# One-hot turned by bf16 matmuls, slot gates from a six-column matmul

## Chip, cores and metric

One NeuronCore of one Trainium2 chip runs the whole program. The metric is the device time of one execution in microseconds. Time before: 1403.58 us, the median of three runs (1403.2 to 1406.02).

## The reference, cut to what matters

Two layers on 256 tokens of width 1024 in fp32. Each layer is a sequence mixer (mLSTM and RG-LRU in the first, S5 and gated linear attention in the second), a layer norm, a mixture of experts, and a layer norm. The change lies in the mixture of experts alone:

```python
scores = sigmoid(xt @ router_w)                 # 256 tokens x 64 experts
idx    = top 8 experts of a token, from its 4 best groups of 8
wts    = scores[idx] / sum(scores[idx]) * 2.5   # the combine weights
for each expert e, for the tokens b_tok that chose it, with weights b_w:
    xb = xt[b_tok]
    h  = silu(xb @ w_gate[e]) * (xb @ w_up[e])  # 1024 -> 256
    y += scatter((h @ w_down[e]) * b_w)         # 256 -> 1024
out = y + shared expert
```

So every expert's three matrices (1 MB each, 64 experts, two layers) have to be read once, and tokens have to be gathered to the experts' slots and scattered back.

## The kernel before

Four stages run one after the other: mix0, moe0, mix1, moe1. Five engines have a program each, ordered among themselves by counted semaphores. There is no planner; the order on each engine is the order of the code.

**An expert stage.** The router scores all tokens, VectorE (DVE) finds each token's eight experts (`dve_route`), their combine weights `cw` [128 tokens, 2 token tiles, 64 experts] and, by matmuls of the chosen mask with a triangle of ones, the rank of each token within its expert. An expert has 64 slots (`CAP`) in a pass; tokens past that would take further passes (`npass`, one here). Experts run in pairs, 128 slots side by side, 32 pairs a layer; two pairs make a group of four, for which the weights have four places in SBUF (`ew`). The loop in `pe_moe` (L960) takes eight experts a turn, two groups (`v`) of two pairs (`u`).

**The one-hot.** For a group, DVE compares the ranks with the slot numbers (`select`, L1622) and so writes `onehot`, [128 tokens, 2 tiles, 4 experts, 64 slots] of ones and noughts in fp32r. For each pair it multiplies the pair's half by the combine weights into `gated` (`weigh`, L1629). The gather (L927) multiplies the tokens, split in a high and a low part (`h_top`, `h_low`), by `onehot`: 16 matmuls a pair. The scatter (L908) needs the one-hot the other way round, slots on partitions, and each slot's weight as a column. For that TensorE (PE) transposes `gated` in two fp32 transposes into bank 6 (`turn_gates`, L917). From the bank DVE sums each row over all tokens, which gives the slot's weight `slot_gate` (L1636), and compares with nought, which gives `onehotT` (L1637), both in `turned`.

**PE's order in one pair** (lines of the profile): 32 gate and up matmuls (L974), 8 scatter matmuls of the pair before (L908), 2 transposes of the hidden tile (L985), the turn of the next pair's `gated` (L917), 16 gather matmuls for the group after (L927), 16 down matmuls (L1001). A matmul of plain fp32 counts as two instructions, a transpose and an fp32r matmul as one. Before the loop one turn stands ahead of the first gather. A PE instruction in the trace is a weight load (PEld) and a matmul (PE); the names read out<-moving,stationary.

**The other engines in one pair.** ScalarE (ACT) computes silu (L1178), copies the low half of the gather out of its bank (L1167) and scales half of the down output by `slot_gate` (L1181). DVE selects (first pair of a group), weighs, makes the product (L1667), copies the turned hidden tile (L1670), runs `turned`, copies the high half of the gather (L1643) and scales the rest of the output (L1675 to L1682). SyncE issues all DMAs: a pair's next gate and up weights when PE has read the old ones (L280), its down weights when the down matmuls are done (L360). They are needed two pairs later.

Of the kernel before, what the change touches and what calls it, by code (L numbers as in the profile page):

```python
# [7 lines left out]
BF16 = mybir.dt.bfloat16  # L8
FR = mybir.dt.float32r
I32 = mybir.dt.int32  # L10
ALU = mybir.AluOpType
ACT = mybir.ActivationFunctionType
AX = mybir.AxisListType
# [72 lines left out]
def build(nc, A, out, stages=("mix0", "moe0", "mix1", "moe1")):  # L86
    ctx = ExitStack()
    with ctx:
# [3 lines left out]
        def sb(name, shape, dt=F32):  # L92
            return ctx.enter_context(nc.sbuf_tensor(name, shape, dt))
# [4 lines left out]
        def sems(prefix, names):  # L98
# [30 lines left out]
        slot_gate = sb("slot_gate", [P, 2])  # L129
        xg = sb("gathered_xT", [P, KC, 2 * CAP])  # L130
        sg = sb("silu_gate", [P, DE])
        hslot = sb("hidden", [P, DE])
# [51 lines left out]
        MO = [sems(f"moe{l}_", "router_in tA tD hT_a hT_d rank_next sh_gu sh_silu sh_hidden scores_psum scores "  # L184
                   "chosen rank_psum npass gather_lo gather_hi onehot gated pt_full pt_ready "
                   "xg_lo xg_hi gu_full silu hidden ht_full ht_ready y_lo_full y_hi_full y_lo y_hi "
# [684 lines left out]
        def pe_moe(pe, l):  # L871
# [41 lines left out]

            def turn_gates(par):

                for t in range(TT):
                    last = nc.tensor.transpose(bank[6][:, t * P:(t + 1) * P],  # L917
                                               gated[:, par, t, :, :].rearrange("p a s -> p (a s)"), ident[:, :])
                last.then_inc(m["pt_full"], 1)
# [24 lines left out]
            pe.wait_ge(m["low_part"], TT)  # L944
            pe.wait_ge(m["gated"], 1)
            turn_gates(0)
            gather(0)

# [10 lines left out]
            with pe.Fori(0, npass) as ps:  # L959
                with pe.Fori(0, NE // (2 * NSLOT)) as it:  # L960
                    for v in range(2):
                        for u in range(2):
# [26 lines left out]

                            pe.wait_ge(m["gated"], n + 2)  # L990
                            turn_gates(1 - u)
                            pe.wait_ge(m["onehot"], g + 2)
# [543 lines left out]
        def dve_route(dve, l, chain):  # L1536
# [48 lines left out]
            chain.link(last)  # L1585
            chain.link(nc.vector.tensor_copy(cw[:, :, NE:NE + NSLOT], cw[:, :, 0:NSLOT]))

            dve.wait_ge(m["rank_psum"], 1)
# [16 lines left out]
        def dve_moe(dve, l, chain):  # L1605
# [13 lines left out]

            def select(e):  # L1620

                nc.vector.tensor_tensor(onehot[:, :, :, :], slots,  # L1622
                                        rank[:, :, bass.ds(e, NSLOT)].unsqueeze(3).broadcast_to([P, TT, NSLOT, CAP]),
                                        ALU.is_equal).then_inc(m["onehot"], 1)

            def weigh(u, e, selected):

                dve.wait_ge(m["onehot"], selected)
                nc.vector.tensor_tensor(gated[:, u, :, :, :], onehot[:, :, 2 * u:2 * u + 2, :],  # L1629
                                        cw[:, :, bass.ds(e, 2)].unsqueeze(3).broadcast_to([P, TT, 2, CAP]),  # L1630
                                        ALU.mult).then_inc(m["gated"], 1)

            def turned(par, n):
                dve.wait_ge(m["pt_full"], n)

                nc.vector.tensor_reduce(slot_gate[:, par:par + 1], bank[6][:, 0:TT * P], AX.X, ALU.add)  # L1636
                nc.vector.tensor_scalar(onehotT[:, par, :, :], bank[6][:, 0:TT * P].rearrange("p (t s) -> p t s", t=TT),  # L1637
                                        0.0, None, ALU.not_equal).then_inc(m["pt_ready"], 1)

# [5 lines left out]

            select(0)
            weigh(0, 0, 1)
            weigh(1, 2, 1)
            dve.wait_ge(m["sh_silu"], 1)
# [6 lines left out]
            with dve.Fori(0, npass) as ps:  # L1656
                with dve.Fori(0, NE // (2 * NSLOT)) as it:
                    for v in range(2):
                        for u in range(2):
# [3 lines left out]
                            if u == 0:  # L1663
                                select(e)
                            weigh(u, e + 2 * u, g + 2)
                            dve.wait_ge(m["silu"], n + 1)
# [98 lines left out]
```

## Time and profile before

| what | value |
|---|---|
| median of three runs | 1403.58 us |
| the profiled execution, its time | 1401.56 us |
| its span | 1399.8 us |
| PE busy | 1310.8 us (94%) |
| PE weight loads busy | 702.6 us (50%) |
| DVE busy | 583.4 us (42%) |
| ACT busy | 192.4 us (14%) |
| DMA, share of 16 engines (queue 1) | 78.9% |
| mean granted TensorE clock | 0.96 |

The span is the time from the first to the last instruction; the execution's own time is 1.8 us longer. Busy times are sums over instructions of an engine that overlap with those of others. Matmuls are pipelined, so a matmul's length in the trace is longer than the time it holds PE: what it holds is read from the start of one to the start of the next. A row of the timeline may merge several instructions (x2): its length then reaches from the first one's start to the last one's end.

### The profile page before, as it was taken

The numbers are of one execution on the slowest core, as the hardware profiler recorded it, in microseconds if no ns is written. First come the engines' busy times: TensorE is split into PE (matmuls) and PEld (weight loads), VectorE is DVE, ScalarE is ACT, GpSimd is POOL, SyncE is SP. The second block draws the span as 40 slices with busy tenths as digits, with TensorE's granted clock in tenths as the row PEclk, the third lists the DMA queues.
The fourth block names the chain that finished last, engine by engine and source line by source line (L and its number), as shares of the span: only waits on it lengthen the run. The fifth ranks groups of instructions, "written<-read, shape, count | busy, mean of one in ns | idle before, by whom it ended". The sixth has DMA issues, their size and how long they took to land. (4 is left out here: it accounts for less than half of the span.)

```text
span 1399.8 us, 16270 instructions
## 1 busy us (share of the span) xinstructions
PE 1310.8 (94%) x6284; PEld 702.6 (50%) x6284; DVE 583.4 (42%) x1143; ACT 192.4 (14%) x317; POOL 135.1 (10%) x121
## 2 busy tenths in 40 slices
PE   7999899999999999999667778999999999999995
PEld 5864655445454454454543443845445445454452
DVE  4244523333333333233888953423323333333335
ACT  3130201111111111111120121201111111111011
POOL 1000100000000000000877720100000000000000
PEclk9999899999999999999887879899999999999998
DMA  5535839999999999996311017679999999999991
GB/s 181 175 120 209 370 154 405 422 421 422 422 421 423 421 422 421 422 423 256 100 61 60 30 63 289 287 318 419 422 422 422 421 422 423 421 422 423 421 422 47
DMA packets 75547, 448.87 MB, mean 321 GB/s; under 512 B 9456, under 2 KB 10496, under 8 KB 25600
## 3 DMA queue, kind: packets, MB, share of 16 engines
q1 hardware_dynamic: 75520, 448.52, 78.9%
q8 instruction: 16, 0.26, 0.1%
q14 instruction: 11, 0.09, 0.0%
HBM read 447.44 MB, written 1.05 MB: 320 GB/s over the span
## 5 line engine op out<-in xcount | busy, mean ns | idle before, releaser
L1001 PE MATMUL bank<-expert_weights,hiddenT 128*64 128x512 f32 x1024 | 233.8, 598 | 0.0
L974 PE MATMUL bank<-expert_weights,hT 128*64 128x512 f32 x1024 | 225.3, 592 | 0.0
L974 PE MATMUL bank<-expert_weights,weight_ring 128*64 128x512 f32 x1024 | 225.2, 592 | 0.0
L1667 DVE TENSOR_TENSOR hidden<-silu_gate,bank 128x256 f32<-128x256 f32 x64 | 27.0, 421 | 333.3 <-ACT silu_gate L1178 333.3
L974 PEld LDWEIGHTS bank<-expert_weights,hT 128*64 128x64 f32 x1024 | 73.4, 137 | 146.5 <-issue 146.5
L974 PEld LDWEIGHTS bank<-expert_weights,weight_ring 128*64 128x64 f32 x1024 | 73.6, 137 | 146.2 <-issue 146.2
L927 PE MATMUL bank<-onehot_r,h_top 128*128 128x256 f32 x544 | 134.2, 289 | 0.0
L927 PE MATMUL bank<-onehot_r,h_low 128*128 128x256 f32 x544 | 127.3, 277 | 0.0
L1001 PEld LDWEIGHTS bank<-expert_weights,hiddenT 128*64 128x64 f32 x1024 | 67.8, 136 | 117.7 <-issue 109.6
L908 PE MATMUL bank<-y_top,onehotT_r 128*128 128x512 f32 x264 | 110.8, 420 | 3.1 <-DVE y_low L1682 3.1
L908 PE MATMUL bank<-y_low,onehotT_r 128*128 128x512 f32 x264 | 104.5, 396 | 0.0
L927 PEld LDWEIGHTS bank<-onehot_r,h_low 128*128 128x128 f32 x544 | 102.5, 188 | 0.5 <-issue 0.5
L927 PEld LDWEIGHTS bank<-onehot_r,h_top 128*128 128x128 f32 x544 | 102.3, 188 | 0.5 <-issue 0.5
L573 PE MATMUL bank<-hT,weight_ring 128*128 128x256 f32 x384 | 85.6, 384 | 0.5 <-PE bank L573 0.3
L908 PEld LDWEIGHTS bank<-y_top,onehotT_r 128*128 128x128 f32 x264 | 49.4, 187 | 65.3 <-issue 51.9
L1178 ACT ACTIVATE silu_gate<-bank 128x256 f32<-128x256 f32 x64 | 24.6, 385 | 404.7 <-PE bank L974 404.7
L573 PEld LDWEIGHTS bank<-hT,weight_ring 128*128 128x128 f32 x384 | 73.4, 193 | 12.7 <-issue 2.7
L1675 DVE TENSOR_SCALAR y_top<-bank,slot_gate 128x512 fp32r<-128x512 f32 x64 | 48.1, 751 | 75.9 <-PE bank L1001 75.9
L1181 ACT ACTIVATE y_top<-bank,slot_gate 128x512 fp32r<-128x512 f32 x64 | 44.0, 688 | 250.5 <-PE bank L1001 250.5
L1682 DVE SCALAR_TENSOR_TENSOR y_low<-bank,slot_gate,y_top 128x512 fp32r<-128x512 f32 x64 | 48.0, 751 | 57.6 <-ACT y_top L1181 57.6
L1670 DVE COPY hiddenT<-bank 128x256 f32<-128x256 f32 x64 | 27.2, 425 | 92.1 <-PE bank L985 92.1
L583 PE MATMUL bank<-weight_ring,hT 128*128 128x512 f32 x128 | 59.9, 625 | 0.0
(311 smaller groups left out, 1236.2 us busy)
## 6 DMA issues: line engine op xcount, KB each, us to landing
expert_weights<-in_exp_w_gate SPq DMA_DIRECT2D x128, 1024.0 KB, 11.0
expert_weights<-in_exp_w_up SPq DMA_DIRECT2D x128, 1024.0 KB, 13.1
expert_weights<-in_exp_w_down SPq DMA_DIRECT2D x128, 1024.0 KB, 12.4
weight_ring<-in_w_in_even SPq DMA_DIRECT2D x6, 2048.0 KB, 10.3
weight_ring<-in_w_out SPq DMA_DIRECT2D x4, 2048.0 KB, 7.5
weight_ring<-in_w_in_odd SPq DMA_DIRECT2D x4, 2048.0 KB, 9.9
ln_w<-in_ln_w SPq DMA_DIRECT2D x4, 512.0 KB, 13.1
ln_b<-in_ln_b SPq DMA_DIRECT2D x4, 512.0 KB, 14.0
```

Source lines behind the costliest of these rows:

```text
L573: last = nc.tensor.matmul(B.tile(f"{name}{i}")[:, a * SEQ:(a + 1) * SEQ], w[:, c, (2 * i + a) * P:(2 * i + a + 1) * P], hT[:, c, :], start ...
L583: last = nc.tensor.matmul(B.tile(f"{name}{t}")[:, :], hT[:, c, t * P:(t + 1) * P], w[:, c, :], start=(c == 0), stop=(c == KC - 1))
L908: last = nc.tensor.matmul(bank[2 * t + n][:, :], onehotT[:, par, t, :], part[:, n * 512:(n + 1) * 512], start=False, stop=(done and part i ...
L927: last = nc.tensor.matmul(bank[4 + k // 2][:, (k % 2) * SEQ:(k % 2 + 1) * SEQ], part[:, t, c, :], onehot[:, t, :, :].rearrange("p a s -> p ...
L974: last = nc.tensor.matmul(bank[6][a * CAP:(a + 1) * CAP, :].rearrange("p (w f) -> p w f", w=2), xq[:, c, s0:s0 + CAP], ew_gu(2 * u + a, c) ...
L1001: last = nc.tensor.matmul(bank[b][a * CAP:(a + 1) * CAP, :], hm[:, j, a * CAP:(a + 1) * CAP], ew_d(2 * u + a)[:, j, half * 512:(half + 1) ...
L1178: nc.scalar.activation(sg[:, :], bank[6][:, 0:DE], ACT.Silu).then_inc(m["silu"], 1)
L1181: nc.scalar.activation(y_top[:, 512:1024], bank[5][:, :], ACT.Copy, scale=slot_gate[:, u:u + 1])\
L1667: nc.vector.tensor_tensor(hslot[:, :], sg[:, :], bank[6][:, DE:2 * DE], ALU.mult)\
L1670: nc.vector.tensor_copy(hm[:, :, :], bank[7][:, 0:JE * P].rearrange("p (j s) -> p j s", j=JE))\
L1675: nc.vector.tensor_scalar(y_top[:, 0:512], bank[4][:, :], slot_gate[:, u:u + 1], None, ALU.mult)\
L1682: nc.vector.scalar_tensor_tensor(out=y_low[:, 512:1024], in0=bank[5][:, :], scalar=slot_gate[:, u:u + 1], in1=y_top[:, 512:1024], op0=ALU. ...
```

## The change

`gated` and its multiplications are gone. After each `select`, DVE copies the one-hot of four experts to bf16 (`flat_onehot`, two buffers `v`) and signals `flat`. PE's `turn` runs two plain bf16 matmuls with the pair's 128 one-hot columns as stationary and a bf16 identity (128 columns) as moving operand, which writes the turned one-hot to bank 6, and then two more with the same stationary blocks and six moving columns, accumulated over the two token tiles: the combine weights of the pair's two experts in three bf16 parts (`gate_part`). DVE adds the three parts with two reductions over 64 partitions each, and copies the turned one-hot out of the bank. `dve_route` gains the splitting of `cw` into three bf16 parts and a bf16 copy of the identity. The new tiles lie in the room of `xg`, which holds something only while the second mixer starts.

```diff
--- before.py
+++ after.py
@@ -128,6 +128,10 @@
         onehotT = nc.alloc_sbuf_tensor_at("onehotT_r", [P, 2, TT, P], FR, offset=onehotT_at)
         slot_gate = sb("slot_gate", [P, 2])
         xg = sb("gathered_xT", [P, KC, 2 * CAP])
+        turn_room = xg[:, :, :].rearrange("p c s -> p (c s)").bitcast(BF16)
+        flat_onehot = turn_room[:, 0:2 * TT * NSLOT * CAP].rearrange("p (v t a s) -> p v t a s", v=2, t=TT, a=NSLOT)
+        ident_b = turn_room[:, 1024:1024 + P]
+        gate_part = turn_room[:, 1152:1152 + TT * 3 * (NE + NSLOT)].rearrange("p (t i e) -> p t i e", t=TT, i=3)
         sg = sb("silu_gate", [P, DE])
         hslot = sb("hidden", [P, DE])
         hm = sb("hiddenT", [P, JE, P])
@@ -182,7 +186,7 @@
                  "ln_stats ln_std")
         LN = [sems(f"ln{k}_", "params") for k in range(4)]
         MO = [sems(f"moe{l}_", "router_in tA tD hT_a hT_d rank_next sh_gu sh_silu sh_hidden scores_psum scores "
-                   "chosen rank_psum npass gather_lo gather_hi onehot gated pt_full pt_ready "
+                   "chosen rank_psum npass gather_lo gather_hi onehot flat pt_full pt_ready "
                    "xg_lo xg_hi gu_full silu hidden ht_full ht_ready y_lo_full y_hi_full y_lo y_hi "
                    "acc_full top_parts low_part y_parts") for l in range(2)]
         M0 = sems("m0_", "params full done_a done_d splus rows em xc lam_exp log_a a_t gain root "
@@ -911,11 +915,15 @@
                     if done:
                         last.then_inc(m["acc_full"], 1)
 
-            def turn_gates(par):
+            def turn(v, pair, e):
 
                 for t in range(TT):
-                    last = nc.tensor.transpose(bank[6][:, t * P:(t + 1) * P],
-                                               gated[:, par, t, :, :].rearrange("p a s -> p (a s)"), ident[:, :])
+                    w = flat_onehot[:, v, t, 2 * pair:2 * pair + 2, :].rearrange("p a s -> p (a s)")
+                    nc.tensor.matmul(bank[6][:, t * P:(t + 1) * P], w, ident_b, start=True, stop=True)
+                for t in range(TT):
+                    w = flat_onehot[:, v, t, 2 * pair:2 * pair + 2, :].rearrange("p a s -> p (a s)")
+                    last = nc.tensor.matmul(bank[6][:, 2 * P:2 * P + 6].rearrange("p (i a) -> p i a", i=3), w,
+                                            gate_part[:, t, :, bass.ds(e, 2)], start=(t == 0), stop=(t == TT - 1))
                 last.then_inc(m["pt_full"], 1)
 
             def gather(half):
@@ -942,8 +950,8 @@
                 return last
 
             pe.wait_ge(m["low_part"], TT)
-            pe.wait_ge(m["gated"], 1)
-            turn_gates(0)
+            pe.wait_ge(m["flat"], 1)
+            turn(0, 0, 0)
             gather(0)
 
             ring_arrived(pe, f"sh_d{l}")
@@ -987,8 +995,8 @@
                                                            ident[:, :])
                             last.then_inc(m["ht_full"], 1)
 
-                            pe.wait_ge(m["gated"], n + 2)
-                            turn_gates(1 - u)
+                            pe.wait_ge(m["flat"], g + 1 + u)
+                            turn(v ^ u, 1 - u, (it * 4 + 2 * v + u) * 2 + 2)
                             pe.wait_ge(m["onehot"], g + 2)
                             gather(u)
                             pe.wait_ge(m["ht_ready"], n + 1)
@@ -1584,6 +1592,14 @@
                                                ALU.mult, ALU.mult)
             chain.link(last)
             chain.link(nc.vector.tensor_copy(cw[:, :, NE:NE + NSLOT], cw[:, :, 0:NSLOT]))
+            for i in range(2):
+                chain.link(nc.vector.tensor_copy(gate_part[:, :, i, :], cw[:, :, :]))
+                last = nc.vector.tensor_tensor(gate_part[:, :, 2, :] if i else cw[:, :, :], cw[:, :, :],
+                                               gate_part[:, :, i, :], ALU.subtract)
+                if i == 0:
+                    chain.link(last)
+            last = nc.vector.tensor_copy(ident_b, ident[:, :])
+            chain.link(last)
 
             dve.wait_ge(m["rank_psum"], 1)
 
@@ -1617,25 +1633,24 @@
             npass = dve.value_load(npass_i[0:1, 0:1], min_val=1, max_val=MAX_PASS)
             slots = iota[:, :].unsqueeze(1).unsqueeze(1).broadcast_to([P, TT, NSLOT, CAP])
 
-            def select(e):
+            def select(v, e, n):
 
                 nc.vector.tensor_tensor(onehot[:, :, :, :], slots,
                                         rank[:, :, bass.ds(e, NSLOT)].unsqueeze(3).broadcast_to([P, TT, NSLOT, CAP]),
                                         ALU.is_equal).then_inc(m["onehot"], 1)
-
-            def weigh(u, e, selected):
-
-                dve.wait_ge(m["onehot"], selected)
-                nc.vector.tensor_tensor(gated[:, u, :, :, :], onehot[:, :, 2 * u:2 * u + 2, :],
-                                        cw[:, :, bass.ds(e, 2)].unsqueeze(3).broadcast_to([P, TT, 2, CAP]),
-                                        ALU.mult).then_inc(m["gated"], 1)
+                dve.wait_ge(m["onehot"], n)
+                nc.vector.tensor_copy(flat_onehot[:, v, :, :, :], onehot[:, :, :, :]).then_inc(m["flat"], 1)
 
             def turned(par, n):
                 dve.wait_ge(m["pt_full"], n)
 
-                nc.vector.tensor_reduce(slot_gate[:, par:par + 1], bank[6][:, 0:TT * P], AX.X, ALU.add)
-                nc.vector.tensor_scalar(onehotT[:, par, :, :], bank[6][:, 0:TT * P].rearrange("p (t s) -> p t s", t=TT),
-                                        0.0, None, ALU.not_equal).then_inc(m["pt_ready"], 1)
+                for a in range(2):
+                    lo = a * CAP
+                    nc.vector.tensor_reduce(slot_gate[lo:lo + CAP, par:par + 1],
+                                            bank[6][lo:lo + CAP, 2 * P:2 * P + 6].rearrange("p (i a) -> p a i", i=3)[:, a, :],
+                                            AX.X, ALU.add)
+                nc.vector.tensor_copy(onehotT[:, par, :, :], bank[6][:, 0:TT * P].rearrange("p (t s) -> p t s", t=TT))\
+                  .then_inc(m["pt_ready"], 1)
 
             def gathered(v, half, n):
                 dve.wait_ge(m["gather_hi"], n)
@@ -1643,9 +1658,7 @@
                 nc.vector.tensor_copy(quad_tokens(l, v)[:, c:c + 2, :], bank[5][:, :].rearrange("p (c s) -> p c s", c=2))\
                   .then_inc(m["xg_hi"], 1)
 
-            select(0)
-            weigh(0, 0, 1)
-            weigh(1, 2, 1)
+            select(0, 0, 1)
             dve.wait_ge(m["sh_silu"], 1)
             dve.wait_ge(m["sh_gu"], 2)
             nc.vector.tensor_tensor(shid[l], sh_silu[l], bank[1][:, :].rearrange("p (j t) -> p j t", j=JE), ALU.mult)\
@@ -1661,8 +1674,7 @@
                             g = ps * (NE // NSLOT) + it * 2 + v
                             e = it * 2 * NSLOT + NSLOT * v + NSLOT
                             if u == 0:
-                                select(e)
-                            weigh(u, e + 2 * u, g + 2)
+                                select(1 - v, e, g + 2)
                             dve.wait_ge(m["silu"], n + 1)
                             nc.vector.tensor_tensor(hslot[:, :], sg[:, :], bank[6][:, DE:2 * DE], ALU.mult)\
                               .then_inc(m["hidden"], 1)
```

## Rows read from the trace of the kernel before

**Rows 1.** The stretches of both expert loops: us, busy of each engine, clock, DMA.

```profile
200.00:600.00 400.00, 400.00 (x2058) 195.15 (x2056) 138.69 (x257) 44.82 (x81) 0.00 (x0) 1.00 1.01 420
...
950.00:1350.00 400.00, 400.00 (x2057) 195.18 (x2058) 138.87 (x257) 44.82 (x81) 0.00 (x0) 1.00 1.01 422
```

**Rows 2.** The chain of waits, second expert loop: start, us, what.

```profile
968.43 6.87 PE bank L974 x32
...
983.22 6.87 PE bank L974 x32
```

**Rows 3.** DMA issues early and late in the first loop: last column us to landing.

```profile
expert_weights<-in_exp_w_up SPq DMA_DIRECT2D x4, 1024.0 KB, 12.1
...
expert_weights<-in_exp_w_up SPq DMA_DIRECT2D x4, 1024.0 KB, 15.4
```

**Rows 4.** The timeline of one pair of the first loop: start, us, what.

```profile
402.88 0.42 DVE L1667 TENSOR_TENSOR hidden<-silu_gate,bank 128x256 f32<-128x256 f32 x1 [4.66 <-ACT silu_gate L1178]
...
404.03 0.38 SPq L281 DMA_DIRECT2D expert_weights<-in_exp_w_up  x1
...
404.43 0.26 PEld L917 LDWEIGHTS bank<-ident,gated_onehot 128*128 128x128 f32 x2
404.54 0.38 PE L917 MATMUL bank<-ident,gated_onehot 128*128 128x128 f32 x2
...
404.89 0.28 PE L927 MATMUL bank<-onehot_r,h_low 128*128 128x256 f32 x1
...
405.08 0.41 DVE L1636 TENSOR_REDUCE slot_gate<-bank 128x1 f32<-128x256 f32 x1
...
406.48 0.28 PE L927 MATMUL bank<-onehot_r,h_low 128*128 128x256 f32 x1
...
406.79 0.69 DVE L1643 COPY hT<-bank 128x512 f32<-128x512 f32 x1 [0.96 <-PE bank L927]
...
410.17 7.04 PE L974 MATMUL bank<-expert_weights,weight_ring 128*64 128x512 f32 x32
```

**Rows 5.** Weight loads by line and form, whole span: busy us, mean ns.

```profile
L927 PEld LDWEIGHTS bank<-onehot_r,h_low 128*128 128x128 f32 x544 | 102.5, 188 | 0.5 <-issue 0.5
...
L917 PEld LDWEIGHTS bank<-ident,gated_onehot 128*128 128x128 f32 x132 | 17.0, 144 | 0.2
...
L648 PEld LDWEIGHTS bank<-ident,gate_rows 4*128 4x128 f32 x4 | 0.3, 136 | 0.7 <-issue 0.7
...
L898 PEld LDWEIGHTS bank<-chosen,ones 128*1 128x1 f32 x4 | 0.2, 81 | 0.1
```

**Rows 6.** The timeline of the first mixer's small transposes.

```profile
61.24 0.32 PEld L648 LDWEIGHTS bank<-ident,gate_rows 4*128 4x128 f32 x4 [0.68 <-issue]
```

**Rows 7.** PE's timeline while the ranks are computed, first expert stage.

```profile
169.49 0.39 PE L896 MATMUL bank<-chosen,ones 128*128 128x64 f32 x2
169.71 0.39 PE L897 MATMUL bank<-chosen,upper_strict 128*128 128x64 f32 x2
170.03 0.27 PE L898 MATMUL bank<-chosen,ones 128*1 128x64 f32 x2
170.14 0.28 PE L899 MATMUL bank<-chosen,ones 128*1 128x64 f32 x2
```

**Rows 8.** Register and branch operations of PE's sequencer in one pair of pairs.

```profile
L992 PEldq ALU_OP  x1: 32/32/32, 403.4 to 403.4; - x1
...
L960 PEldq COMPARE_BRANCH  x1: 207/207/207, 422.4 to 422.4; - x1
```

**Rows 9.** The timeline of the routing in both layers.

```profile
170.52 0.21 DVE L1590 TENSOR_REDUCE cnt<-bank 1x1 f32<-1x64 f32 x1 [2.53 <-PE bank L899]
...
175.23 0.76 DVE L1629 TENSOR_TENSOR gated_onehot<-onehot_r,combine_w 128x256 f32<-128x256 f32 x2
...
177.36 0.38 PE L917 MATMUL bank<-ident,gated_onehot 128*128 128x128 f32 x2
...
891.26 0.21 DVE L1590 TENSOR_REDUCE cnt<-bank 1x1 f32<-1x64 f32 x1 [2.00 <-PE bank L899]
```

## The prediction, made before the changed kernel was run

> **What bounds the kernel now.** I began with the stretches of the span. Both expert loops (200 to 600 and 950 to 1350 us) show PE busy 400 of 400 us at granted clock 1.00, DVE at 35%, ACT at 11%, and the DMA engines at a share of 1.01 with 420 to 422 GB/s [rows 1]. So two resources look full, and the change touches only one. To decide between them I read the chain of waits: in the loop it never leaves PE, and it repeats with a period of 14.78 us (L974 starts at 968.43 and 983.22) [rows 2]. A repeat that exact, with no DMA in the chain, is PE's own pace.
>
> What the DMA does behind it is seen in the time from issue to landing: for the `w_up` transfers 12.1 us early in the first loop and 15.4 us at its end [rows 3]. It grows by 3.3 us over about 26 pairs, 0.13 us a pair, so the queue is slower than PE by that much and lives on a lead. The lead is large: the last `w_up` transfer of a pair of slots is issued at 404.03, and the next pair to use these slots starts one period after the one at 410.17, at 424.95, which is 20.9 us later [rows 4]. Against 15.4 us at the loop's end about 5 us are left. Any PE time saved up to 5 us over a loop (0.16 us a pair) is kept, and any PE time added lands in full. The same holds on the other side of PE: DVE idles 4.66 us before L1667 [rows 4]. Everything is therefore decided by how many nanoseconds the changed instructions take on PE, times 66: 32 pairs in each of two loops and one turn ahead of each (132 transposes of `gated_onehot`, two a turn [rows 5]).
>
> **What goes.** Two fp32 transposes a turn. From the first of them (404.54) to the second gather matmul (404.89) are 0.35 us; one gather matmul is 0.114 us (404.89 to 406.48 in 14 steps), so the two transposes hold PE for 0.236 us [rows 4]. The weight load of the first gather matmul passes beside the second transpose in this time.
>
> **What comes on PE.** Four pairs of load and matmul, all with a 128-column bf16 stationary block: two with 128 moving columns, two with 6. No bf16 operand occurs in the trace, so each price is bounded by neighbours.
> - Load of 128 columns, short kind. The four transposes of L648 have 128 stationary and only 4 moving columns, which is the shape of the gate matmul. Their loads are 136 ns each [rows 5] and four span 0.32 us: (0.32-0.136)/3 = 0.061 us from one to the next [rows 6]. The transposes of L917 load in 144 ns as well [rows 5].
> - Load of 128 columns, long kind. Plain fp32 and fp32r loads take 188 ns against 81 ns for one column [rows 5]: 0.107 us for 128 columns.
> - Matmul of 128 columns at one column a cycle: half of a gather matmul's 256, 0.057 us.
> - Matmul of 6 columns: between nothing and the 0.055 us that one with 64 takes (two in 170.03 to 170.14) [rows 7].
>
> I take the short load for bf16: the row of the same shape shows it, and that half the bytes a column don't load slower than these is my assumption. Then three of the four pairs end one every 0.061 us. The fourth is different: the load of the first gather matmul (long, 0.107 us) starts when the last gate matmul starts, as loads here start with the matmul before them (the turn's first load at 404.43 stands 0.11 us, one transpose, ahead of its first matmul at 404.54 [rows 4]), and six columns hide none of it. Sum of a turn: 3 x 0.061 + 0.107 = 0.290 us, against 0.236: **+0.054 us, times 66 = +3.6 us**. Of what was won by halving the transposes' work, the two extra loads and the uncovered load take more than all.
>
> **The sequencer.** The gate matmuls address `gate_part` by a register on PE, which adds a few register operations before them. DVE releases `hidden` at 402.88+0.42 = 403.30, PE's sequencer is at L992, already past the turn, at 403.4 [rows 8], and the first load of the turn only runs at 404.43 [rows 4]: 1.0 us of lead. Register operations there take 0.03 to 0.21 us [rows 8]; two to four of them, an estimate, are 0.1 to 0.8 us, hidden by the scatter matmuls. With the cover gone each would cost its own length times 64. The new wait on `flat` stands where that on `gated` stood; behind it queue the turn, the gather and L1001. It is met early: the one-hot of the next group is written in the first of a group's two pairs and turned first in the second.
>
> **DVE.** Per group of four experts two multiplications of 0.4 us go [rows 9] and one copy of 512 elements comes, at most the 0.69 us that such a copy out of a bank takes [rows 4]; after PE, a reduction and a comparison of 0.41 us each become two small reductions (0.21 us, by L1590) and a copy of at most 0.42 [rows 4, 9]. The gathered copy waits for PE until 406.79 in any case [rows 4]. Nought, from both sides. In the routing, five new operations, at most 0.4 us each by the multiplication of L1629, make at most 2.0 us, and they stand in front of a wait on PE of 2.53 us (2.00 in the second layer) [rows 9]. Without this cover they could come through as 2.0 us a layer less the 1.4 us by which the first one-hot (ready at 175.99) is ahead of PE's turn at 177.36, 0.6 us. Nought again. In the mix stages nothing is edited.
>
> **The sum.** The profiled execution took 1401.6 us (span 1399.8), the three runs a median of 1403.6. 1401.6+3.6 = 1405.2 on the first footing, 1403.6+3.6 = 1407.2 on the second; I forecast **1407** for the median. What a measurement can tell from no change is 0.2%, 2.8 us.
>
> The Trainium skill ("TensorE: Matmul & The Clock Gate", LDWEIGHTS) puts a load at its columns over 1.2 GHz, 107 ns for 128 whatever the type. Rows 5 agree for the plain fp32r load, and rows 6 disagree for the transposes' (61 ns); by that rule bf16 costs what rival C costs. The same page (Weight-path perf modes) says that 128 columns of a type other than fp32 get a fast load; by that it is rival B, and no row here shows such a load. "Perfetto Trace Analysis" (Transposes) says that transposing should use the transpose and not a plain matmul, which speaks against the edit, while a plain bf16 matmul of this size is in no row here.
>
> **Rivals.**
> - A, the forecast, +3.6 us; its own range is +2 to +5.5 us (0.03 to 0.08 us a turn), 1405.5 to 1409. Chance 0.42, a fifth of which lies under 2.8 us.
> - B, bf16 loads are so short that they vanish behind the matmuls. A turn is 2 x 0.057, 0.03 for the gate pair (the middle of its bounds) and the uncovered 0.107: 0.251 us, +0.015, +1 us, 1404.6. For it: fewer bytes. Against: the short loads of L648 follow each other at 61 ns and no faster [rows 6]. Chance 0.26.
> - C, bf16 loads are of the long kind, like every load here that isn't a transpose's. Four times 0.107 is 0.428 us, +0.192, +12.7 us, 1416.3. For it: every load of 128 columns for a plain matmul in the rows takes it [rows 5]. Against: those are all four-byte types. Chance 0.17.
> - D, on the other side: loads as in B, and the gather's first load is also hidden, because a load may start before the matmul ahead of it. 2 x 0.057 + 2 x 0.03 = 0.174 us, -0.062, **-4.1 us**, 1399.5. It decides from 0.236 us a turn downwards. Against it: no load in the trace starts earlier than the matmul ahead of it. Chance 0.10.
> - E, changing the kind of operand drains the array, as changing the width does: the two matmuls of L897, behind which the stationary width goes from 128 columns to 1, hold PE for 0.32 us (169.71 to 170.03), the two of L896 before them for 0.22 [rows 7]: 0.10 us for one change. Two such changes a turn are +0.2 us on top of A, +13, about 1420; a sequencer that falls behind looks alike. Against it: fp32r to transposes to fp32r shows none. Chance 0.05.
>
> **How the numbers follow.** Faster is D: 0.10. Within 0.2% are B and the low fifth of A: 0.26+0.09 = 0.35. Slower is the rest: 0.33+0.17+0.05 = 0.55. The range runs from 1402.5 (B's lower side) to 1417 (C); it leaves out D and E, 0.15.
>
> **What would show it.** In the changed profile: bf16 loads of about 140 ns (A), near 100 (B) or 188 (C); from the first bf16 matmul to the second gather matmul 0.40 us (A), 0.36 (B), 0.54 (C), against 0.35; the first gather matmul about 0.11 us later behind the last gate matmul than the pairs ahead of it are apart; a period of 14.84 us instead of 14.78; DVE's share a little lower with no effect; and landing times that grow by less over the loop. The prediction is wrong if the period falls, if a wait on `flat` holds PE, or if register operations stand in front of a late load.

## The result, and the profile after

The changed kernel takes **1411.18 us** (median of 7 runs, 1408.28 to 1412.66), beside 1403.86 us for the kernel before on the same chip (7 runs, 1401.83 to 1406.52). The ratio is 1.0048, with a 95% interval of 1.0034 to 1.0061: slower, by 4.8 to 8.6 us. The forecast was slower by 3.4 us. The sign held, and the time lies in the stated range, but above 1409 us, where the forecast's own part of that range (rival A) ended. The size did not hold: part of it is traced to two terms of the sum below, and why the larger of them arises stays open.

The page of the changed kernel begins so (engines, busy time, instructions):

```profile
span 1410.9 us, 16656 instructions
PE 1323.4 (94%) x6416; PEld 709.3 (50%) x6416; DVE 572.4 (41%) x1185; ACT 192.3 (14%) x317; POOL 134.5 (10%) x121
```

PE has 132 instructions more, two for each of 66 turns, and DVE is busy 11 us less. The stretches of its two expert loops, with the columns of [rows 1]:

```profile
200.00:600.00 400.00, 400.00 (x2101) 195.98 (x2102) 133.11 (x269) 44.62 (x81) 0.00 (x0) 1.00 1.01 419
960.00:1360.00 400.00, 400.00 (x2100) 195.95 (x2096) 132.42 (x268) 44.79 (x81) 0.00 (x0) 1.00 1.01 422
```

PE is still busy all the time at granted clock 1.00, and the DMA engines are as full as before. DVE fell by 5.6 us in the first loop's stretch, and this bought nothing: its idle time ahead of the product, 4.66 us in [rows 4], became 4.75.

```profile
408.48 0.42 DVE L1679 TENSOR_TENSOR hidden<-silu_gate,bank 128x256 f32<-128x256 f32 x1 [4.75 <-ACT silu_gate L1186]
```

The chain of waits in the second loop, to be held against [rows 2] (start, us, what; one pair and the start of the next):

```profile
962.04 6.87 PE bank L982 x32
968.91 2.07 PE bank L912 x8
970.98 0.23 PE bank L993 x2
971.21 0.11 PE bank L922 x2
971.32 0.03 PE bank L925 x2
971.35 1.99 PE bank L935 x16
973.34 3.58 PE bank L1009 x16
976.92 6.87 PE bank L982 x32
```

The same view of the kernel before:

```profile
975.30 2.06 PE bank L908 x8
977.36 0.23 PE bank L985 x2
977.59 0.22 PE bank L917 x2
977.80 1.83 PE bank L927 x16
979.63 3.58 PE bank L1001 x16
```

The period is 14.88 us instead of 14.79 (983.22 less 968.43 in [rows 2]). Gate and up matmuls (6.87), hidden tile (0.23) and down matmuls (3.58) are what they were, and the scatter (2.07 instead of 2.06) nearly so. The turn itself fell from 0.22 to 0.14, and the **gather, in which nothing was edited, rose from 1.83 to 1.99**. That 0.16 us is two things, as the timeline of one pair shows:

```profile
410.15 0.27 PE L922 MATMUL bank<-gathered_xT 128*128 128x128 bf16 x2
410.26 0.20 PE L925 MATMUL bank<-gathered_xT 128*128 x2
410.31 0.36 PE L935 MATMUL bank<-onehot_r,h_top 128*128 128x256 f32 x1
410.51 0.28 PE L935 MATMUL bank<-onehot_r,h_low 128*128 128x256 f32 x1
...
412.16 0.28 PE L935 MATMUL bank<-onehot_r,h_low 128*128 128x256 f32 x1
```

First, the last six-column matmul starts at 410.288 by the nanosecond starts (the row merges two), and the second gather matmul 0.226 us after it. One gather step of that is 0.114, and 0.112 remain for a matmul whose like takes 0.028 us: the gather's first weight load starts with it, at 410.29, and little covers the load. In the kernel before, the last transpose stands 0.235 us ahead of the second gather matmul, but it holds PE for 0.109 us itself, so the load costs next to nothing there.

```profile
410.29 0.19 PEld L935 LDWEIGHTS bank<-onehot_r,h_top 128*128 128x128 f32 x1
```

(The 0.20 us between the first two gather matmuls' records is no sign of this: it is 0.21 in the kernel before as well, and 0.20 to 0.21 in the loops of every kernel below.) Second, from the second gather matmul to the last one are 1.65 us for 14 steps, 0.1179 us each, where [rows 4] have 1.59 us, 0.1136 each. By the start times of the instructions, which the trace keeps to the nanosecond, a pair splits so (us):

| kernel | period | from first turn matmul to second gather matmul | a gather step |
|---|---|---|---|
| before | 14.787 | 0.344 | 0.1137 |
| after | 14.880 | 0.365 | 0.1178 |
| difference | +0.093 | +0.021 | 14 x 0.0041 = +0.058 |

The remaining 0.014 us is in the eight scatter matmuls, unedited too (0.010: single steps of theirs take 0.234 us instead of 0.229), and in the step from the gather to the down matmuls (0.004). Between the first pairs' start and the last one's a loop takes 461.25 us instead of 458.44, +2.81. Over both loops that is 5.6 us.

The two profiled executions lie 11.1 us apart, more than that, because they also differ ahead of the first loop. The turn that precedes it starts at 181.8 us, against 177.36 in [rows 9]. Most of this is not the change's: a second execution of the changed kernel runs its first gather at 177.67 us instead of 181.94, and against it the first profile is 2.1 us late at 18.5 us already, at granted clock 1.00, and 3.9 us at 83 us, ahead of everything edited. Why is not known. The granted clock differs as well: over 145 to 175 us, which holds the whole stretch at the lower of its two levels, 1.2 GHz, its mean is 0.72 after and 0.77 before, 16.8 us at that level instead of 13.8. Both kernels start the first gather early in some executions and late in others: over the eleven later profiles anywhere from 177.3 to 182.0 us, with no order by kernel. The changed kernel's second execution, with its first gather at 177.67 against 177.50 before, can be compared stage by stage: span 1406.6 against 1399.8 us, of which the loops are 2.9 and 2.8, the stretch between them 0.8, and the rest 0.3.

### The profile page after: what moved, and what is told of

Same layout as the page of the kernel before. It is cut to its first block and busy times, and to the rows that moved or that the text cites. A ratio compares the mean times of both kernels' runs of the same rounds, so it can differ in the third digit from the quotient of the medians.

```text
span 1410.9 us, 16656 instructions
## 1 busy us (share of the span) xinstructions
PE 1323.4 (94%) x6416; PEld 709.3 (50%) x6416; DVE 572.4 (41%) x1185; ACT 192.3 (14%) x317; POOL 134.5 (10%) x121
## 5 line engine op out<-in xcount | busy, mean ns | idle before, releaser
L935 PE MATMUL bank<-onehot_r,h_top 128*128 128x256 f32 x544 | 137.4, 292 | 0.0
L935 PE MATMUL bank<-onehot_r,h_low 128*128 128x256 f32 x544 | 131.0, 281 | 0.0
```

Source lines behind the costliest of these rows:

```text
L935: last = nc.tensor.matmul(bank[4 + k // 2][:, (k % 2) * SEQ:(k % 2 + 1) * SEQ], part[:, t, c, :], onehot[:, t, :, :].rearrange("p a s -> p ...
```

## The experiments

Nine other kernels ran, and the kernel before and the changed one once more each, in three groups (1, 2, 5, 6; 3, 4, 7, 8; 9 to 11). Each group was timed beside the kernel before on its own chip. The edits are shown in outline. Where only one execution was measured, its time says little, as executions of one kernel lie up to 5 us apart, and the trace's periods are the evidence.

**1. The turn ahead of the hidden tile's transposes.** Does the uncovered load vanish if transposes follow the turn, and is it the bf16 operand or the small matmul that costs?

```diff
-   hidden transposes (L993)
-   pe.wait_ge(m["flat"], g + 1 + u)
-   turn(v ^ u, 1 - u, ...)
+   pe.wait_ge(m["flat"], g + 1 + u)
+   turn(v ^ u, 1 - u, ...)
+   hidden transposes (now L995)
```

> The changed kernel with the turn moved ahead of the two hidden transposes; nothing else differs. The changed kernel's pair takes 14.88 us against 14.787 before: 0.020 of it up to the second gather matmul, 0.06 in the gather, whose matmuls stand 0.1178 us apart instead of 0.1137. Theory 1 (the load of the first gather matmul is uncovered behind the six-column matmul, and an uncovered load there also puts the gather into its slower step): both go, the step is 0.1137, from the first matmul after the scatter to the second gather matmul 0.535 us instead of 0.592 (0.570 before), the pair 14.75 us, 2 us below the kernel before. Rival 2 (the slower step has to do with the bf16 operands or the code, not with what stands right ahead of the gather): the step stays 0.118, the pair 14.82, 2 us above the kernel before.

Measured: 1407.53 us (6 runs), ratio 1.0032 (1.0020 to 1.0045), period 14.833, which is neither 14.75 nor 14.82. Its chain:

```profile
979.93 2.05 PE bank L912 x8
981.98 0.13 PE bank L922 x2
982.10 0.03 PE bank L925 x2
982.14 0.35 PE bank L995 x2
982.48 1.83 PE bank L935 x16
```

The 0.11 us did not vanish, it moved: the gather is back at 1.83, but the hidden transposes hold 0.35 instead of 0.23. My expectation had missed that their load is of the long kind too. The rows by form of the kernel before have it at 196 ns, where the transposes of `gated` took 144 [rows 5]. It goes with the tile and not with the place: in experiment 6, where the two change places, they are 204 and 138. The hidden tile is read with a stride of two elements and `gated` contiguously, which may be the reason; no run changed the stride alone. Here what stands behind the six-column matmul with a long load pays. Note also the gather: exactly 1.83, its step the fast one (0.1143 after the first few). That this came with a mere swap was the first sign that the slow step is not in the gather's own code.

**2. Without the six-column matmuls.**

```diff
-   for t in range(TT):
-       last = nc.tensor.matmul(bank[6][:, 2*P:2*P+6]..., w, gate_part[:, t, :, bass.ds(e, 2)], ...)
```

> The changed kernel without the two six-column matmuls; the slot weights are then read from old contents of the bank, so the output isn't the reference's. Theory 1: the load of the first gather matmul stands behind a matmul of 128 columns (0.055 us) and is half uncovered, the pair falls by 0.085 us by the two matmuls alone; the step stays at 0.118 since a part is uncovered, pair 14.80 us. Rival 2 (bf16 operands make the step slow): the same 0.118. Rival 3 (the short six-column matmuls as such make the step slow, by their place or their register operations): step 0.1137, pair 14.73 us.

Measured in one execution: 1402.45 us, period 14.800, 0.080 us less than the changed kernel. The second gather matmul comes at 9.458 us of the pair instead of 9.536. That is two pairs of load and matmul at 0.028, and some 0.02 more, because the gather's long load now stands behind a matmul of 0.055 us, which covers half of it. The output is not the reference's here, as the slot weights are left out. The gather step stayed slow, 0.1178. So the gate matmuls are worth 0.08 us a pair, and they are not what slows the gather.

**3. The gate matmuls ahead of the identity ones.**

```diff
     for t in range(TT):
-        ... matmul(bank[6][:, t * P:(t + 1) * P], w, ident_b)       # 128 columns
+        ... matmul(bank[6][:, 2 * P:2 * P + 6], w, gate_part[...])  # 6 columns
     for t in range(TT):
-        ... matmul(bank[6][:, 2 * P:2 * P + 6], w, gate_part[...])
+        ... matmul(bank[6][:, t * P:(t + 1) * P], w, ident_b)
```

> The changed kernel with the two six-column matmuls ahead of the two with 128 columns. Theory of the uncovered load: the load of the first gather matmul (0.11 us) now stands beside a matmul of 0.055 us instead of 0.028, so the turn is 0.03 us shorter and the pair takes 14.85 us with the slow step of the gather, 14.79 with the fast one. Rival (the turn's cost lies in the number of loads and matmuls): no change from 14.88.

Measured in one execution: 1402.86 us. The turn is 0.03 us shorter, as expected. The time is below the median of the kernel before, yet the loops are 1.3 us longer each than in its trace. The gather step was fast for pairs 2 to 10 of the first loop (period 14.79) and slow for the rest (14.85), and in the second loop it was fast for pairs 1 to 9 and slow for the rest. The instructions of these pairs are the same, and the starts of DVE's work during the gather, relative to it, agree within 0.01 us. ACT's copy out of the gather's bank starts 0.014 to 0.019 us later at the slow step, as it waits for gather matmuls.

**4. One 134-column matmul a tile instead of two matmuls.** Identity and the pair's six gate columns lie side by side in a tile that DVE fills, so a turn is two loads and two matmuls, and DVE adds six values a slot instead of three.

```diff
+   # in outline; DVE writes the identity once a layer and the six columns once a pair
+   mix_b[:, pair, t, 0:P] = identity;  mix_b[:, pair, t, P:P+6] = gate_part[:, t, :, e:e+2]
     for t in range(TT):
-        matmul(bank[6][:, t*P:(t+1)*P], w, ident_b);  matmul(bank[6][:, 2*P:2*P+6], w, gate_part...)
+        matmul(bank[6][:, t*(P+6):(t+1)*(P+6)], w, mix_b[:, pair, t, :])
```

> Identity and six gate columns in one moving operand of 134 columns, two matmuls a turn in place of four, the turn where the changed kernel has it, behind the hidden transposes. In the run with the turn ahead of them the hidden tile's own load proved to be of the long kind, so the uncovered 0.11 us only moved there. By the sums of the four loads so far: from the first hidden transpose to the second gather matmul 0.51 us against 0.570 before and 0.592 in the changed kernel. With the fast step of the gather 14.73 us a pair, 4 us below the kernel before (ratio 0.997); with the slow step 14.79, no difference from before. If the six-value sums or the copy of the weights on DVE held anything up, the pair would take over 14.8 and PE would wait for them.

Measured: 1404.99 us (10 runs), ratio 1.0000 (0.9988 to 1.0012), period 14.80 with the slow gather step, where 14.79 was expected for that step.

**5. The same, ahead of the hidden transposes.**

> Identity and six gate columns stand side by side in one moving operand of 134 columns (DVE copies a pair's six weights there), so the turn is two bf16 matmuls instead of four, and it stands ahead of the hidden transposes; DVE adds six values a slot instead of three. Theory 1: two loads and matmuls of 0.058 us, the gather's first load covered by a transpose, step 0.1137: 0.456 us from the first matmul after the scatter to the second gather matmul against 0.570 before, 0.11 us a pair, 7 us below the kernel before (ratio 0.995). With the slow step of rival 2: 3.5 us below (0.9975). If the DMA queue becomes the bound instead (it is 0.13 us a pair slower than PE before), waits of PE on the weights appear late in a loop and the gain is smaller; by the 5 us of lead left before, it should not.

Measured: 1404.17 us (10 runs), ratio 0.9998 (0.9985 to 1.0010). Here the gather step alternates from pair to pair, as the chain shows (start, us, what):

```profile
966.84 0.28 PE bank L995 x2
967.12 1.89 PE bank L933 x16
...
981.65 0.29 PE bank L995 x2
981.94 1.83 PE bank L933 x16
...
996.40 0.28 PE bank L995 x2
996.68 1.89 PE bank L933 x16
```

Slow and fast pairs take 14.802 and 14.758 us. The 7 us expected did not come: from the first matmul after the scatter to the second gather matmul are 0.535 us instead of the 0.456 expected, as the hidden tile's long load is half uncovered here too (its transposes stand 0.164 us apart instead of 0.109), and every other gather is slow. Experiments 4 and 5 win back what the change lost. Neither is measurably faster than the kernel before.

**6. The kernel before, its turn ahead of the hidden transposes.**

> The kernel before with its fp32 turn moved ahead of the hidden transposes; four transposes in another order. Both theories of the changed kernel: no change, pair 14.787 us, step 0.1137, ratio 1.000. It shows what the order alone does, and how far two executions of the same work lie apart. If moving the turn costs anything, it is because the hidden tile is turned 0.22 us later and its copy is waited for, which has over 1 us to spare.

Measured: 1405.16 us (10 runs), ratio 1.0008 (0.9996 to 1.0019), period 14.793, fast step. The order alone is worth nothing that the times show.

**7 and 8. Both kernels once more.**

> The kernel before, a second profile. The gather's matmuls stand 0.1137 us apart in its loops and 0.118 apart ahead of them; in a run of the changed kernel with the turn merged and moved they stood 0.114 and 0.1178 apart in turns, pair by pair, with one and the same code. Theory 1 (the step depends on the order of instructions): 0.1137 and 14.787 us a pair again. Rival 2 (the step is a matter of the execution, drawn anew each time): another mix of the two, up to 0.06 us a pair more, and this would be the spread of 5 us between executions of the kernel before.

> The changed kernel, a second profile. Theory 1 (the step comes from the instructions ahead of the gather): 0.1178 and 14.880 us a pair again, in both loops. Rival 2 (drawn anew in each execution): the step is 0.1137 in part of the pairs, and the pair takes 14.82 us there; then the change's own price is 0.03 us a pair, 2 us in all, and the rest is luck of the profiled execution.

Measured, one execution each: 1405.45 and 1408.33 us, periods 14.787 and 14.880 to the nanosecond as in the first profiles, steps 0.1137 and 0.1178. Inside the loops the gather's state is not drawn anew in each execution. At their start it can differ: the changed kernel's very first gather ran at 0.1137 in the first profile and at 0.1179 in the second, and that of the first pair at 0.1145 and 0.1178.

**9. The turn with fp32r operands.** The same four matmuls, the weights still rounded to bf16 parts.

```diff
-   turn_room = xg[...].bitcast(BF16);  ident_b, gate_part in it
+   turn_room, ident, gate_part as FR tiles of four bytes an element
```

> The changed kernel with the same four matmuls a turn, their operands held as fp32r instead of bf16 (the weights are rounded to bf16 parts as before, so that the values are the same). If the bf16 operands are what makes the turn's loads short enough to vanish behind the matmuls (98 ns in the record), the four loads are now of the long kind (188 ns) and come one every 0.107 us: from the first turn matmul to the second gather matmul 0.54 to 0.56 us instead of 0.365, a pair of 15.05 to 15.08 us, about +11 to +13 us over the changed kernel, near 1422. If a small matmul's load is short whatever the type, the pair stays at 14.88 and the time at 1411.

Measured in one execution: 1419.31 us, beside 1406.34 for the kernel before. The loads by form, this kernel and the changed one (busy us, mean ns):

```profile
L928 PEld LDWEIGHTS bank<-ident_r,turn_room_r 128*128 128x128 f32 x132 | 20.6, 195 | 0.1
L931 PEld LDWEIGHTS bank<-gate_room_r,turn_room_r 128*128 128x128 f32 x132 | 20.1, 192 | 0.0
```

```profile
L922 PEld LDWEIGHTS bank<-gathered_xT 128*128 128x128 bf16 x132 | 13.5, 102 | 1.0
L925 PEld LDWEIGHTS bank<-gathered_xT 128*128 128x128 bf16 x132 | 10.1, 98 | 0.0
```

And its chain, where the turn is 0.35 us instead of 0.14:

```profile
973.74 0.18 PE bank L928 x2
973.92 0.17 PE bank L931 x2
974.09 1.95 PE bank L941 x16
```

The second gather matmul comes at 9.727 us of the pair, 0.191 later than in the changed kernel and 0.222 later than in the kernel before; for the latter rival C had 0.192. (The first turn matmul's record starts 0.09 us earlier here, so the interval from it, 0.65 us, doesn't compare with the others; the place in the pair does.) The period is 15.020, not the 15.05 to 15.08 expected, because the gather step was fast here (0.1144). So it is the bf16 operands, not the small matmul, that make the load short.

**10. One six-column matmul more.** The first is issued twice.

```diff
-   for t in range(TT):
+   for k, t in enumerate([0] + list(range(TT))):
```

> The changed kernel with the first of its two six-column matmuls issued twice (the first result is overwritten), which adds one bf16 load and one matmul of six columns to a turn and nothing else. If such a pair costs its 0.028 us, the second gather matmul comes 0.028 us later, and a pair takes 14.908 us with the gather's slow step (0.1178) or 14.85 with the fast one (0.1137 to 0.1143). If the step of the gather depends on when PE arrives at it, a shift of 0.028 us may flip it; if something in the changed kernel's gather itself is slower, it stays at 0.1178.

Measured in one execution: 1412.10 us. The chain early and late in the second loop:

```profile
970.94 0.11 PE bank L922 x2
971.05 0.06 PE bank L925 x3
971.10 1.94 PE bank L935 x16
973.04 3.58 PE bank L1009 x16
...
1312.75 0.11 PE bank L922 x2
1312.86 0.06 PE bank L925 x3
1312.92 1.99 PE bank L935 x16
1314.91 3.58 PE bank L1009 x16
```

The kernel with more work on PE has the **shorter** pair: 14.845 to 14.853 us in 19 of the 31 periods of the first loop, against 14.880 of the changed kernel. From its first turn matmul to the second gather matmul are 0.025 us more (0.391), its scatter is 0.008 shorter, so that the gather comes 0.017 us later in the pair, and it runs at the fast step. In the last seven periods of each loop the step is slow and the pair takes 14.907, which is 14.880 and one matmul of 0.027. One more load and matmul ahead of it, with no other edit, thus flips the gather's state in most pairs, as the expectation's second case had it. That the later arrival does it, and not the added instructions as such, is argued and not shown.

**11. The kernel before with a third transpose.**

```diff
     def turn_gates(par):
-        for t in range(TT):
+        for t in [0] + list(range(TT)):
```

> The kernel before with the first of its two transposes issued twice (same result), one fp32 transpose more a turn. If every nanosecond on PE lands in the time, the pair grows from 14.787 by one transpose, 0.11 us, to 14.90, and the time by 66 x 0.11 = 7 us, to 1411. If the slow DMA queue sets the pace at some point instead, or PE had slack, it grows by less. If the gather's step flips from 0.1137 to 0.1178 with such a shift alone, the pair comes out at 14.96 and the time at 1414 to 1415.

Measured in one execution: 1413.36 us, 7.0 over a single execution of the kernel before beside it, period 14.893. The chain:

```profile
971.24 0.23 PE bank L985 x2
971.47 0.33 PE bank L917 x3
971.80 1.83 PE bank L927 x16
```

One transpose added 0.106 us to the pair, and 3.28 us to each loop between its first and last pair; 66 x 0.106 is 7.0 us. (That the two times differ by just this is partly luck.) PE's time lands in full, with no slack and no help from the DMA queue; and the step stayed fast, so not every shift flips it.

## Why the prediction was right, and where not

- **What sets the pace: held.** PE alone. The chain never leaves it, and experiment 11 shows the exchange rate of one to one.
- **The DMA lead: held.** In the second loop the `w_up` transfers land in 12.3 us at 960 to 990 us and in 13.2 at 1320 to 1350:

```profile
expert_weights<-in_exp_w_up SPq DMA_DIRECT2D x4, 1024.0 KB, 12.3
```

```profile
expert_weights<-in_exp_w_up SPq DMA_DIRECT2D x4, 1024.0 KB, 13.2
```

The kernel before has 11.4 and 14.5 there:

```profile
expert_weights<-in_exp_w_up SPq DMA_DIRECT2D x4, 1024.0 KB, 11.4
```

```profile
expert_weights<-in_exp_w_up SPq DMA_DIRECT2D x4, 1024.0 KB, 14.5
```

Over some 24 pairs the time to landing grows by 0.04 us a pair instead of 0.13, less by about the 0.09 that the pair became longer, as said: a slower pair leaves the queue more of its lead.

- **What goes: held**, 0.230 by start times against the 0.236 read.
- **The price of a bf16 load: missed.** I took the short kind of the transposes, 0.061 us from one to the next. The records are 98 to 102 ns, and the two identity matmuls stand 0.055 apart, the two gate matmuls 0.028: the loads vanish behind them. That is rival B, and its sum was exact: 2 x 0.057 + 0.03 + 0.107 = 0.251, measured 0.365 less one gather matmul of 0.114 = 0.251 (its single terms are 0.111, 0.028 and 0.112). So of the forecast +0.054 us a turn only +0.021 came from the turn. The assumption at fault was that half the bytes load no faster than the four-byte transposes of [rows 6]; I called it one and still gave it the larger chance. The Trainium skill ("TensorE: Matmul & The Clock Gate", Weight-path perf modes) has 128 columns of a type other than fp32 take a fast load; the 98 ns here against 192 in experiment 9 agree.
- **The gather's load uncovered: held.** The second gather matmul starts 0.226 us after the last six-column matmul, 0.112 more than a step of 0.114. Experiment 1 moved the 0.11 us to another victim and experiments 2 and 3 covered part of it. Rival D, a load that starts earlier than the matmul ahead of it, has no support: the gather's first load and the last gate matmul start together.
- **Work that was not edited costs the same: missed, and this is the larger part.** The sum had no term for the gather. Its step went from 0.1137 to 0.1178 us, 0.058 us a pair, about 3.7 us of the kernel. With the fast step the changed kernel's pair would be near 14.82 (an estimate from 14.880 less 0.058), some 2 us slower than before in all, between rival B and the forecast. The scatter's 0.010 is of the same kind.
- **Sequencer: held.** Two register operations of L925 a pair take 51 to 79 ns each and are done 0.9 us ahead of the turn's first load.

```profile
L925 PEldq FUSED_REGOPS  x128: 51/60/79, 201.0 to 1386.6; - x128
```

- **The wait on `flat`: held.** No idle time stands ahead of the turn's matmuls (last column, by form):

```profile
L922 PE MATMUL bank<-gathered_xT 128*128 128x128 bf16 x132 | 18.1, 219 | 0.0
```

- **Routing: held.** The five new operations take 1.3 us and came out of the wait on PE, which is 1.80 us here, and 1.45 in the second execution, instead of the 2.53 of [rows 9]. In that second execution the operation behind the wait starts at 170.66 us, against 170.52 in [rows 9].

```profile
174.93 0.21 DVE L1606 TENSOR_REDUCE cnt<-bank 1x1 f32<-1x64 f32 x1 [1.80 <-PE bank L903]
```

- **Rivals C and E: refuted.** C would have needed loads of 188 ns (experiment 9 is C's case, at 1419.31 us beside 1406.34). No drain of the array shows at the changes between fp32, bf16 and fp32r.
- **What would show it.** The record of 98 ns pointed at B, the 0.365 us from first turn matmul to second gather matmul at B too (0.36), but the period of 14.88 lay beyond A's 14.84. The forecast's 0.054 us a pair came within a factor of two of the 0.093 measured because two errors offset each other: one term was too large by 0.033 us, and terms of 0.072 (0.058 of them the gather's step) were missing. That the time lay in the stated range was luck in part: it is above A's 1409, and the range held it only because it reached up to C's 1417, and C is refuted. Without the slow step the difference would have been some 2 us, less than the 2.8 that the prediction called measurable.

**What stays open** is what sets the gather's step. The traces show where the time sits: in every kernel a gather matmul's load starts 0.003 us after the matmul ahead of it, and the load's own matmul follows 0.1100 us later at the fast step and 0.1144 at the slow one. As to the cause, it is, inside the loops, not the execution (7 and 8), not the gate matmuls (2), not bf16 as such (1 has the fast step, 5 both), not the instruction order alone (3, 5 and 10 have both steps in the same code), and not the load on DMA alone: the kernel before runs the two gathers ahead of its first loop at the slow step, while the DMA share is 0.00 (176 to 186 us). One load and matmul more, 0.025 us, can flip it (10) and a transpose of 0.106 need not (11). A dependence on the phase at which the gather begins fits all of these, but no run measured that phase, and the switch behind pair 10 in experiment 3 is unexplained.

## What to carry to other kernels

Where one engine is busy all the time, price an edit by the start-to-start times of its neighbours too: an instruction that follows a very short one pays for its own weight load, and code that was not touched may change its pace by 4%. Give unedited work a band of its own (here 0 to 0.06 us a pair) when the forecast hangs on hundredths of a microsecond. Before splitting one matmul into a large and a tiny one, try widening the large one: here six more columns in the same matmul cost less than two extra loads and the uncovered one behind them.

## What was not expected of the hardware

- Sixteen equal gather matmuls (128 x 128 stationary, 256 columns, fp32r) run at either of two steps, 0.1137 to 0.1145 or 0.1178 us, at the same granted clock. Two kernels profiled twice repeated their loop's period to the nanosecond, though not the step of the first gathers. A kernel can alternate pair by pair (14.758 and 14.802 us), and can switch in the middle of a loop and stay so to its end.
- A bf16 load of 128 columns is 98 ns in the record and can follow another at 0.028 us behind a six-column matmul; an fp32r load of the same shape is 192 to 195.
- The load of one fp32 transpose of 128 x 128 is 144 ns in the record (138 in experiment 6) and that of another 196 (204 there). The second one's source has a stride of two elements; that this is the reason is not shown. Behind a six-column matmul (experiment 1) it costs about the 0.11 us of a plain load.
